# Tanh in place of exp/ln chains, and a convolution read from an SBUF tile, in the recurrent branch of a transformer layer

## What was changed

Both sigmoids become tanh (sigmoid(z) = 0.5 + 0.5 tanh(z/2)), with the halves folded into scales, biases and later exponents; the gelu likewise. The convolution's input is copied from PSUM to an SBUF tile `lx` of 515 columns, with three carried columns in front, so that every tap is one full-width operation; the first tap moves to ScalarE, the carry to GpSimd. The pool H5 shrinks from 22 to 16 slots, and a pool of 4 slots for `lx` is new. The scheduler's model of ScalarE's activation tables now has Tanh with Exp in one set and Exp with Ln in another; choosing an operation of another set costs 20 us of priority.

```diff
+SWITCH = 20.0
+SETS = {AF.Exp: ("exp", "ln"), AF.Ln: ("ln",), AF.Tanh: ("exp",), AF.Silu: ("silu",), AF.Sigmoid: ("sig",), AF.Sin: ("sin",)}
...
-                    if e == "act" and o.table is not None and o.table != table:
-                        st += 1.4
-                    cand.append((st, -o.prio + ALPHA * o.idx, o.idx, o))
+                    sw = e == "act" and o.table is not None and table not in o.table
+                    cand.append((st, -o.prio + ALPHA * o.idx + (SWITCH if sw else 0.0), o.idx, o))
...
-            if o.eng == "act" and o.table is not None:
-                table = o.table
+            if o.eng == "act" and o.table is not None and table not in o.table:
+                table = o.table[0]
+                st += 1.3
...
-        H5 = R.pool(S, "b512", 256, 22)
+        H5 = R.pool(S, "b512", 256, 16)
+        LX = R.pool(S, "lx", 516, 4)
...
-            S.op("dve", lambda e: e.tensor_scalar(cv.ap, pl.ap, colp[:, cc, 3:4], colp[:, cc, 4:5], ALU.mult, ALU.add),
-                 reads=[pl, colp_b], writes=[cv])
+            lx = S.v(LX)
+            S.op("pool", lambda e: e.tensor_copy(lx[:, 0:3], carry[:, cc, 0:3]), reads=[carry_b[cc]], writes=[lx])
+            S.op("act", lambda e: e.copy(lx[:, 3:515], pl.ap), reads=[pl], writes=[lx])
+            S.op("act", lambda e: e.activation(cv.ap, pl.ap, AF.Identity, bias=colp[:, cc, 4:5], scale=colp[:, cc, 3:4]), reads=[pl, colp_b], writes=[cv])
             for j in range(2, -1, -1):
-                sh = 3 - j
-                S.op("dve", lambda e, j=j, sh=sh: e.scalar_tensor_tensor(
-                    cv[:, sh:512], pl[:, 0:512 - sh], colp[:, cc, j:j + 1], cv[:, sh:512], ALU.mult, ALU.add),
-                    reads=[pl, colp_b, cv], writes=[cv])
-            if blk > 0:
-                for j in range(3):
-                    S.op("dve", lambda e, j=j: e.scalar_tensor_tensor(
-                        cv[:, 0:3 - j], carry[:, cc, j:3], colp[:, cc, j:j + 1], cv[:, 0:3 - j], ALU.mult, ALU.add),
-                        reads=[carry_b[cc], colp_b, cv], writes=[cv])
-            S.op("dve", lambda e: e.tensor_copy(carry[:, cc, 0:3], pl[:, 509:512]), reads=[pl], writes=[carry_b[cc]])
+                S.op("dve", lambda e, j=j: e.scalar_tensor_tensor(
+                    cv.ap, lx[:, j:j + 512], colp[:, cc, j:j + 1], cv.ap, ALU.mult, ALU.add),
+                    reads=[lx, colp_b, cv], writes=[cv])
+            S.op("pool", lambda e: e.tensor_copy(carry[:, cc, 0:3], lx[:, 512:515]), reads=[lx], writes=[carry_b[cc]])
...
-            S.op("act", lambda e: e.activation(t0.ap, pga.ap, A.Exp, scale=-1.0, bias=der[:, cc, 2:3]), reads=[pga, der_b], writes=[t0])
-            S.op("act", lambda e: e.activation(t4.ap, pgx.ap, A.Exp, scale=-1.0, bias=der[:, cc, 3:4]), reads=[pgx, der_b], writes=[t4])
-            S.op("act", lambda e: e.activation(t0.ap, t0.ap, A.Ln, bias=1.0), reads=[t0], writes=[t0])
-            S.op("act", lambda e: e.activation(t0.ap, t0.ap, A.Exp, scale=-1.0), reads=[t0], writes=[t0])
-            S.op("act", lambda e: e.activation(t2.ap, t0.ap, A.Exp, scale=der[:, cc, 0:1]), reads=[t0, der_b], writes=[t2])
-            S.op("act", lambda e: e.activation(t3.ap, t0.ap, A.Exp, scale=der[:, cc, 1:2]), reads=[t0, der_b], writes=[t3])
+            S.op("act", lambda e: e.activation(t0.ap, pga.ap, A.Tanh, scale=0.5, bias=der[:, cc, 2:3]), reads=[pga, der_b], writes=[t0])
+            S.op("act", lambda e: e.activation(t4.ap, pgx.ap, A.Tanh, scale=0.5, bias=der[:, cc, 3:4]), reads=[pgx, der_b], writes=[t4])
+            S.op("act", lambda e: e.activation(t3.ap, t0.ap, A.Exp, scale=der[:, cc, 1:2], bias=der[:, cc, 1:2]), reads=[t0, der_b], writes=[t3])
+            S.op("act", lambda e: e.activation(t2.ap, t0.ap, A.Exp, scale=der[:, cc, 0:1], bias=der[:, cc, 0:1]), reads=[t0, der_b], writes=[t2])
             S.op("act", lambda e: e.activation(t3.ap, t3.ap, A.Ln, scale=-1.0, bias=1.0), reads=[t3], writes=[t3])
-            S.op("act", lambda e: e.activation(t4.ap, t4.ap, A.Ln, bias=1.0), reads=[t4], writes=[t4])
-            S.op("dve", lambda e: e.scalar_tensor_tensor(t3.ap, t3.ap, 0.5, t4.ap, ALU.mult, ALU.subtract), reads=[t3, t4], writes=[t3])
-            S.op("act", lambda e: e.activation(t3.ap, t3.ap, A.Exp), reads=[t3], writes=[t3])
-            S.op("dve", lambda e: e.tensor_tensor(t3.ap, t3.ap, cv.ap, ALU.mult), reads=[t3, cv], writes=[t3])
+            S.op("act", lambda e: e.activation(t3.ap, t3.ap, A.Exp, scale=0.5, bias=lnh_ap), reads=[t3, eps_b], writes=[t3])
+            S.op("dve", lambda e: e.scalar_tensor_tensor(t4.ap, t4.ap, 1.0, cv.ap, ALU.add, ALU.mult), reads=[t4, cv], writes=[t4])
+            S.op("dve", lambda e: e.tensor_tensor(t3.ap, t3.ap, t4.ap, ALU.mult), reads=[t3, t4], writes=[t3])
...
-            S.op("act", lambda e: e.activation(t6.ap, t6.ap, A.Exp, scale=-GELU_C), reads=[t6], writes=[t6])
-            S.op("act", lambda e: e.activation(t6.ap, t6.ap, A.Ln, bias=1.0), reads=[t6], writes=[t6])
-            S.op("act", lambda e: e.activation(t6.ap, t6.ap, A.Exp, scale=-1.0), reads=[t6], writes=[t6])
+            S.op("act", lambda e: e.activation(t6.ap, t6.ap, A.Tanh, scale=0.5 * GELU_C), reads=[t6], writes=[t6])
```

More of the change, by code:

```diff
@@ L88, in activation @@
         self.c += 0.2 + fsize(in_) * 0.00083 + (0.2 if accum_out is not None else 0.0)
[L89 to L92, removed]
+        if func in SETS:
+            self.table = SETS[func]
         return self
@@ L576 @@
 GELU_S = 0.044715 ** 0.5
+LN_HALF = -0.6931471805599453
 DEBUG_STOP = None
@@ L670, in build @@
         print("phase1 words", R.off, "of", RW)
-        mhalf = sb("mhalf", [P, 4]); mh_b = B("mh"); epst = sb("epst", [P, 1]); eps_ap = epst[:, 0:1]
-        S.op("dve", lambda e: e.memset(epst[:], EPS), writes=[eps_b])
+        mhalf = sb("mhalf", [P, 4]); mh_b = B("mh"); epst = sb("epst", [P, 2]); eps_ap = epst[:, 0:1]; lnh_ap = epst[:, 1:2]
+        S.op("dve", lambda e: e.memset(epst[:, 0:1], EPS), writes=[eps_b])
+        S.op("dve", lambda e: e.memset(epst[:, 1:2], LN_HALF), writes=[eps_b])
         S.op("dve", lambda e: e.memset(mhalf[:], -0.5), writes=[mh_b])
@@ L700, in build @@
              reads=[der_b], writes=[der_b])
-        S.op("dve", lambda e: e.tensor_scalar(der[:, :, 0], der[:, :, 5], -8.0, None, ALU.mult),
+        S.op("dve", lambda e: e.tensor_scalar(der[:, :, 0], der[:, :, 5], -4.0, None, ALU.mult),
              reads=[der_b], writes=[der_b])
-        S.op("dve", lambda e: e.tensor_scalar(der[:, :, 1], der[:, :, 5], -16.0, None, ALU.mult),
+        S.op("dve", lambda e: e.tensor_scalar(der[:, :, 1], der[:, :, 5], -8.0, None, ALU.mult),
              reads=[der_b], writes=[der_b])
-        S.op("dve", lambda e: e.tensor_scalar(der[:, :, 2], colp[:, :, 5], -1.0, None, ALU.mult),
+        S.op("dve", lambda e: e.tensor_scalar(der[:, :, 2], colp[:, :, 5], 0.5, None, ALU.mult),
              reads=[colp_b, der_b], writes=[der_b])
-        S.op("dve", lambda e: e.tensor_scalar(der[:, :, 3], colp[:, :, 6], -1.0, None, ALU.mult),
+        S.op("dve", lambda e: e.tensor_scalar(der[:, :, 3], colp[:, :, 6], 0.5, None, ALU.mult),
              reads=[colp_b, der_b], writes=[der_b])
@@ L805, in lru_cc @@
             S.op("dve", lambda e: e.scalar_tensor_tensor(t6.ap, t6.ap, 1.0, plg.ap, ALU.add, ALU.mult), reads=[t6, plg], writes=[t6])
-            S.op("act", lambda e: e.activation(t6.ap, t6.ap, A.Exp, scale=-GELU_C), reads=[t6], writes=[t6])
-            S.op("act", lambda e: e.activation(t6.ap, t6.ap, A.Ln, bias=1.0), reads=[t6], writes=[t6])
-            S.op("act", lambda e: e.activation(t6.ap, t6.ap, A.Exp, scale=-1.0), reads=[t6], writes=[t6])
+            S.op("act", lambda e: e.activation(t6.ap, t6.ap, A.Tanh, scale=0.5 * GELU_C), reads=[t6], writes=[t6])
             S.op("dve", lambda e: e.tensor_tensor(t5.ap, plg.ap, hl.ap, ALU.mult), reads=[plg, hl], writes=[t5])
-            S.op("dve", lambda e: e.tensor_tensor(t5.ap, t5.ap, t6.ap, ALU.mult), reads=[t5, t6], writes=[t5])
-            S.op("act", lambda e: e.activation(sq.ap, t5.ap, A.Square), reads=[t5], writes=[sq])
+            S.op("dve", lambda e: e.scalar_tensor_tensor(t5.ap, t6.ap, 1.0, t5.ap, ALU.add, ALU.mult), reads=[t5, t6], writes=[t5])
+            S.op("act", lambda e: e.activation(sq.ap, t5.ap, A.Square, scale=0.5), reads=[t5], writes=[sq])
             S.op("pool", lambda e: e.tensor_copy(yT.ap, t5.ap), reads=[t5], writes=[yT])
@@ L824, in lru_norm @@
             S.op("act", lambda e: e.activation(rbc.ap, pss.ap, AF.Ln, scale=1.0 / 512.0, bias=eps_ap), reads=[pss, eps_b], writes=[rbc])
-            S.op("act", lambda e: e.activation(rbc.ap, rbc.ap, AF.Exp, scale=-0.5), reads=[rbc], writes=[rbc])
+            S.op("act", lambda e: e.activation(rbc.ap, rbc.ap, AF.Exp, scale=-0.5, bias=lnh_ap), reads=[rbc, eps_b], writes=[rbc])
             for cc in range(4):
```

## What the kernel has to compute

```python
lx = causal_depthwise_conv(lx, conv_w, conv_b)        # 4 taps along the sequence
gate_a = einsum('bshi,hij->bshj', xb, w_a) + b_a
gate_x = einsum('bshi,hij->bshj', xb, w_x) + b_x
r = sigmoid(gate_a); i = sigmoid(gate_x)
log_a = -LRU_C * r * softplus(-lam)                   # LRU_C = 8
a = exp(log_a)
mult = sqrt(-expm1(2.0 * log_a))                      # sqrt(1 - a^2)
bterm = mult * i * x
h = associative_scan(a, bterm)                        # h[t] = a[t] * h[t-1] + bterm[t]
lru = h * gelu(lg)                                    # tanh form of gelu
mix = concatenate([rmsnorm(attn), rmsnorm(lru)])
x = x + mix @ w_out
```

## Baseline

| what | us |
|---|---|
| median of 3 runs | 1550.75 (1549.37 to 1552.88) |
| the profiled execution: its own time | 1552.96 |
| its span in the profile (slowest core, core 0) | 1551.4 |
| spans of the 8 cores | 1510.9 to 1551.4 |
| busy over the span: PE, DVE, ACT, POOL | 1103.8, 733.3, 727.7, 491.0 |

### One profiled run, no edit

The page is one execution under the profiler, slowest core; times in us unless marked ns, Lnnn a source line. Parts: engine busy times, 40 slices in busy tenths (PEclk is TensorE's granted clock), DMA queues, the critical chain, the costliest instruction groups (busy, mean ns, idle before and its releaser), DMA issues.

```text
span 1551.4 us, 24781 instructions; the slowest of 8 cores (1510.9 to 1551.4 us)
## 1 busy us (share of the span) xinstructions
PE 1103.8 (71%) x7772; PEld 716.7 (46%) x7772; DVE 733.3 (47%) x1283; ACT 727.7 (47%) x1376; POOL 491.0 (32%) x576
## 2 busy tenths in 40 slices
PE   2456389724972598870597999988989896852882
PEld 1123145413541354450475776766767674530341
DVE  4899877534752388437421222211212221116983
ACT  4888977625662488620142333332333332313652
POOL 3231132311221133130333433433434353111673
PEclk9767669856985598775698999999999998885986
DMA  9999995997699769935197898998788899568422
GB/s 224 217 142 136 110 106 89 139 135 102 84 136 136 107 90 132 167 129 189 29 237 180 214 219 208 220 241 226 185 227 200 224 162 167 148 214 306 163 109 110
DMA packets 74560, 254.32 MB, mean 164 GB/s; under 512 B 23735, under 2 KB 30647, under 8 KB 56000
## 3 DMA queue, kind: packets, MB, share of 16 engines
q0 software_dynamic: 43984, 134.60, 56.7%
q1 hardware_dynamic: 30448, 118.13, 23.0%
HBM read 434.85 MB, written 120.59 MB: 358 GB/s over the span
## 4 chain that ended last, share of the span: by engine, by line
PE 36%; DMA 26%; issue 12%; DVE 11%; ACT 6%; POOL 4%; another core or an unknown queue 4%; SPq 1%; DVEq 0%; ACTq 0%; POOLq 0%
PE ps L1377 14%; DMA sb_R<-h2scr,sb_R 7%; DMA sb_R<-xin 7%; PE ps L1349 7%; DMA xscr<-sb_R 3%; DMA sb_R<-w_pp 3%; PE ps L966 3%; DMA h2scr<-sb_R 2%; PE ps L1332 2%; PE ps L750 2%; DMA sb_R<-yscr 1%; DVE sb_R L1483 1%; POOL sb_R L1524 1%; PE ps L1003 1%
## 5 line engine op out<-in xcount | busy, mean ns | idle before, releaser
L1377 PE MATMUL ps<-sb_R 128*128 128x256 bf16 x3008 | 347.6, 277 | 6.2 <-DMA sb_R<-wall,sb_R 4.7
L1377 PEld LDWEIGHTS ps<-sb_R 128*128 128x128 bf16 x3008 | 298.7, 99 | 56.2 <-issue 7.1
L1382 DVE TENSOR_TENSOR sb_R<-sb_R,ps 128x512 bf16<-128x512 f32 x94 | 64.6, 688 | 317.7 <-PE ps L1377 269.1
L1359 POOL DMA_INDIRECT yscr<-sb_R x94 | 94.6, 1007 | 337.7 <-DVE sb_R L1356 296.8
L1349 PE MATMUL ps<-sb_R 128*128 128x512 bf16 x752 | 178.2, 390 | 0.8
L1381 ACT ACTIVATE sb_R<-ps 128x512 f32<-128x512 f32 x94 | 56.1, 597 | 258.1 <-PE ps L1377 209.5
L1335 ACT COPY sb_R<-ps 128x1024 bf16<-128x1024 bf16 x94 | 95.2, 1012 | 133.7 <-PE ps L1332 130.0
L1356 DVE COPY sb_R<-ps 128x512 f32<-128x512 f32 x94 | 64.9, 691 | 175.6 <-ACT sb_R L1354 89.7
L1303 POOL DMA_INDIRECT sb_R<-h2scr,sb_R x94 | 97.4, 1036 | 91.0 <-DVE sb_R L1262 62.2
L1349 PEld LDWEIGHTS ps<-sb_R 128*128 128x128 bf16 x752 | 73.0, 100 | 85.7 <-issue 13.9
L840 PE MATMUL ps<-sb_R 128*128 128x512 bf16 x128 | 36.3, 434 | 72.9 <-ACT sb_R L996 71.0
(11 more groups left out here) (248 smaller groups left out, 2098.1 us busy)
## 6 DMA issues: line engine op xcount, KB each, us to landing
wbf<-wall POOLq DMA_DIRECT2D x48, 1024.0 KB, 52.8
sb_R<-wbf SPq DMA_DIRECT2D x48, 1024.0 KB, 13.9
sb_R<-wall POOLq DMA_DIRECT2D x48, 1024.0 KB, 17.0
sb_R<-xin SPq DMA_DIRECT2D x32, 512.0 KB, 24.4
sb_R<-yscr SPq DMA_DIRECT2D x16, 1024.0 KB, 6.4
xscr<-sb_R SPq DMA_DIRECT2D x16, 512.0 KB, 25.0
sb_R<-xscr SPq DMA_DIRECT2D x16, 512.0 KB, 14.0
out<-sb_R SPq DMA_DIRECT2D x16, 512.0 KB, 2.7
```

The source lines that it names most:

```text
L1359: return e.indirect_dma_start(y_d, bass.IndirectOffsetOnAxis(ap=didx[:, blk:blk + 1], axis=0), y.ap, None, bounds_check=breg(e, 2 * T_OWN ...
L1377: ins = e.matmul(pv[:, q * N:(q + 1) * N], lhsT=w_[:, c, f * P:(f + 1) * P], rhs=hT_[:, c, 0:N], start=(c == 0), stop=(c == 7))
```

## Expected

VectorE and ScalarE together were taken to bound the blocks without attention, full DMA engines stretches of those with it. Gains of 2 us and 4 us summed to 6 us, giving 1544.5 us, range 1520 to 1566.

## On the chip

The edit saved 1.2% of the run time.

| what | before | changed |
|---|---|---|
| median, us | 1551.82 (4 runs, 1549.37 to 1555.83) | 1533.01 (4 runs, 1528.92 to 1539.46) |
| ratio to before, 95% interval | | 0.988 (0.9838 to 0.9922) |
| the profiled execution: its own time; its span | 1552.96; 1551.4 | 1528.92; 1527.3 |
| first router tile done, us from the start | 264.0 | 279.5 |
| last router tile done | 691.7 | 668.2 |

A forecast was written before the change was run, and what follows sets the result against it.

The forecast's parts named there:

- About 0.5 us off each: In the four blocks without attention, ScalarE with table loads at 38.4 us stays near VectorE's old 37.5; gain 2 us.
- 1 us off each: Four blocks with attention: table loads and full DMA engines eat most of VectorE's 5.8 us and the gelu's 5; gain 4 us.
- VectorE sheds 44 us, ScalarE 42 less its table loads.: Over 32 channel groups, dropped tap and carries save VectorE some 44 us; fewer passes save ScalarE about 42, before table loads.
- The way to the other side: Table switch per channel group, eight loads per block, ScalarE over 43 us, casts later: 1568 us; slower had chance 0.34.

## Review

### Why the prediction was right in direction and low in size

The forecast was 1544.5 us, 6 us less than before (1550.75 us less 6 is 1544.75), with a chance of 0.50 for faster; the measured change is 18.8 us less, a ratio of 0.988 with an interval of 0.9838 to 0.9922. Its sum had two terms. The first had the wrong sign and the second was ten times too small, so that the time fell into the stated range is in part luck.

*"About 0.5 us off each" of the four blocks without attention, 2 us.* Wrong in sign. The forecast had ScalarE busy 38.4 of 40 us, table loads included, and VectorE 31.7 where it had been 37.5; by these figures the slower of the two engines does not get faster, so the 0.5 us did not follow from them. There is one scan for each channel group; the sixteenth, the last of these blocks, started at 179.5 us instead of 165.3 (14 us later), and the first router tile came at 279.5 instead of 264.0 (medians of eight cores). The lighter VectorE was there, 29.2 us busy of 40, but until the sixteenth scan ScalarE was busy 147 us instead of 128. The forecast had 9 us more there for four blocks (38.4 against 36.1 in each), not 19. It allowed 16 table loads more, and nine more came. What it lacked are some 11 us of passes of block 4 that the new order puts ahead of this scan; and the passes of the four blocks themselves shrank by about 3 us (durations added up), not by 11. VectorE did not leave the chain either: with every scan issued a second time, the sixteenth of them came 20.5 us later, as long as sixteen scans take.

*"1 us off each" of the four blocks with attention, 4 us.* This is the step that failed, by far: from the first to the last router tile it took 388.7 us instead of 427.7, so 39 us came from there. The forecast said that faster arithmetic buys nothing while the DMA engines are full, and that table loads and full DMA engines would eat most of the gain. With the casts of expert weights cut out of both kernels, the same stretch took 307.3 us instead of 321.8. So 14.5 us of the 39 are there without the casts, and the other 24 appear only with them. What was missed is that the change also alters the order in which the engines meet the clogged transfers. With casts under way an x load of the kernel before landed 43.8 us after its issue, without them after 4.2 (medians of eight loads). A reading that fits the traces, though no run isolates it, is that the instruction that stands in front of such a load decides when the next router tile, and behind it the next casts, can start. In the new order the first casts of block 5 follow those of block 4 after 132 us instead of 153, and a hole of 21 us in the DMA engines' work disappears. The hole as such is not the cause: with the load of one x tile held back behind the first router tile of block 4 the 153 us and the hole were back, and the kernel still took 0.9919 of before.

The main cause of the measured gain is the new order of the instructions; the lighter VectorE is the other part, and the gain needs both. With the arithmetic of the change untouched, and one x load held back so that the scheduler again put all router tiles of block 4 ahead of the next squares of x, the ratio to before was 0.9983 (0.9949 to 1.0016) instead of 0.988, and the time 1544.81 us instead of 1533.01, with the same busy time on VectorE (706.8 against 706.3 us) and on ScalarE (737.5 against 735.9). So 12 of the 18.8 us, or more, hang on the order. Which part of the order does it stays open, since that rule made the scheduler plan everything behind it anew. That this order came out a good one was not forecast and is luck as well: four other plans by the same scheduler (that rule, its weaker form, and each half of the change by itself) lie between 0.9919 and 1.0108.

*Does the lighter VectorE count at all?* Yes, but it does not carry the gain by itself. In the order of before, with 28.5 us taken from VectorE by narrowing two taps, the ratio was 0.9938 (0.9895 to 0.9981), half of the change. In the new order, with 42 us of scans added (15 us more than the change had taken from VectorE), it was 1.0055 (1.0029 to 1.0080), and nothing was left of the gain. The convolution alone, which takes 32 us from VectorE and puts 35 us on ScalarE, was slower (1.0108, 1.0029 to 1.0188); the tanh forms alone changed nothing (1.0008). Neither half gives the gain. That one makes room on ScalarE for what the other moves there is a reading of these numbers, as each half also had an order of its own.

*VectorE sheds 44 us, ScalarE 42 less its table loads.* Both terms were too good. VectorE's busy time fell by 27 us. The forecast added up mean durations, and these did fall by 39 us, about 5 less than forecast because a tap from SBUF takes 804 ns instead of 740. But neighbouring records overlap, so that a carry operation recorded at 0.21 us holds the engine for less, and the other 12 us were no time of the engine. ScalarE's busy time rose by 8 us: 22 more table loads are 28 us, and passes with per-partition scale or bias take 0.7 to 0.8 us, where the forecast took 0.63 and 0.59. The number of loads, 27 in the first 620 us against 32 in the forecast, was about right.

*The way to the other side,* a table switch for every group with a loss of 4 us in each of the first four blocks. The switches did not come: the scheduler batched them, 27 loads in the first 620 us for 32 groups, where one return for each group would be 64. It held Ln back for a whole block of four groups, not for two or three: the scans come in fours, on core 6 from 113.0 to 118.1 and from 143.6 to 148.7 us. The loss in the first four blocks did come, 14 us where 16 were priced; the gain behind them covered it.

### What to carry to other kernels

In a kernel whose order is fixed when the program is built, a change of arithmetic is also a change of order; where a stage is clogged by transfers, measure the order by itself (the same arithmetic with one rule on the order, and the same order with the work put back) before the gain is credited to the passes that were saved. Two plans of one scheduler for the same arithmetic lay 1% apart here (0.988 and 0.9983 of before), so a gain of 1.2% can be the plan. A wait in the list of waits is not yet a cost: taking away 96 us of waits for a slot moved them to the next instruction and saved nothing. When work moves from one of two engines that share a stage to the other, look first whether there is room: the convolution alone put 35 us on ScalarE and cost 1.1%.

### What the runs showed of the hardware that was not expected

Each per-partition operand of a ScalarE pass over 128x512 cost 0.08 to 0.11 us: 626 ns with none, 707 with a bias, 719 with a scale (both in fp32 from SBUF), 816 with both. The scale alone is a line of the kernel before, core 0, 0 to 620 us:

```profile
L780 ACT ACTIVATE sb_R<-sb_R,sb_der 128x512 f32<-128x512 f32 x32 | 23.0, 719 | 0.9 <-DVE sb_R L790 0.5
```

The Trainium skill ("ScalarE: Activation LUTs", section "What ACT_TABLE_LOAD costs") says that a pointer operand adds about 93 ns; the trace agrees. So the number of passes alone does not give their cost: a pass of the new form with a scale or a bias takes 0.7 to 0.8 us, not 0.63.

A tap of the convolution with both inputs in SBUF can be slowed while GpSimd works; one with an input in PSUM was not. Durations of the taps (min/median/max ns), kernel before and then the changed kernel:

```profile
L758 DVE SCALAR_TENSOR_TENSOR sb_R<-ps,sb_colp,sb_R x96: 716/741/750, 36.8 to 574.7; 128x511 f32<-128x511 f32 x32, 128x510 f32<-128x510 f32 x32, 128x509 f32<-128x509 f32 x32
```

```profile
L762 DVE SCALAR_TENSOR_TENSOR sb_R<-sb_R,sb_colp x96: 725/746/2015, 36.4 to 572.3; 128x512 f32<-128x512 f32 x96
```

The medians are nearly equal, and the tail differs: all 11 taps above 0.95 us overlap with a copy, cast or product on GpSimd. Overlap alone is not enough, as 39 of the 84 taps up to 0.76 us overlap with GpSimd too. In the kernel before 37 of the 96 taps overlap with GpSimd, and none took more than 0.75 us. The Trainium skill ("SBUF — State Buffer", section "Who interferes with whom") says that a VectorE instruction with two SBUF inputs contends with a GpSimd instruction that reads SBUF; the trace agrees, though no run here took the GpSimd work away.
